# Encoder layer, dense attention's second pass: the output weight's rows scaled on GpSimd and VectorE, three copies moved to ScalarE, and pieces' results taken one sum sooner

## The chip, the cores and the metric

One Trainium2 chip, all 8 of its cores. Each core runs the same program on one sequence of the batch of 8, and the cores exchange nothing. The metric is the device time, in microseconds, of the slowest core. Fewer microseconds are better.

## The reference

One encoder layer on x (8, 4096, 1024). Cut to what matters here:

```
proj = rms_norm(x) @ w_in                     # -> group A (windowed), group B (latent)
o_a  = dilated_attention(...)                 # 8 heads of 64
s    = einsum('bqhd,bkhd->bhqk', q_b, k_b)    # 4 heads, 128 + 64 rotary columns
o_b  = softmax(s * 192**-0.5) @ v_b           # dense, all 4096 keys
mixed = concat([rms_norm(o_a, gout_a), rms_norm(o_b, gout_b)])
x = x + mixed @ w_out                         # w_out (1024, 1024)
x = x + cross_attention(rms_norm(x), rms_norm(mem)) @ w_mo
x = x + (silu(hf @ w_gate) * (hf @ w_up)) @ w_down
```

The two gains gout_a and gout_b are multiplied into the rows of w_out once (its eight blocks of 128 rows are called rows 0 to 7 below), and the result is kept in bfloat16 as the tile `wo`.

## The kernel before, in words

Everything is written out by hand, one instruction stream for each engine, with semaphores between them. The stages are: the input projection (to about 345 us), the windowed attention (to about 570 us), the dense attention (570 to 1338 us) and then, for each of 8 groups of 512 tokens, the output projection, the cross-attention and the feed-forward part (to the end).

Dense attention runs in two passes (`hp` 0 and 1) of two heads each. A pass first builds its queries, keys and values. TensorE fills 48 PSUM results, numbered k = 48 hp to 48 hp + 47, in turn into four banks. ScalarE copies out the even k, VectorE the odd k (`out_of_bank`), and TensorE may fill bank k only when k - 4 is copied (`bank_of`). In the second pass the denominators of the last sweep of the first pass, `D5(7)`, stand in TensorE's order behind k = 53.

Then come eight sweeps (q = 8 hp to 8 hp + 7), one for each block of 512 queries. A sweep has 32 key tiles (kt). For each, TensorE makes the scores (`S5`, lines 829 to 838) in one of three PSUM slots, ScalarE takes their exponential (line 1462), TensorE multiplies with the values (`PV5`, line 869), and VectorE adds the exponentials of tiles 2 to 28 up (lines 1866 and 1869, one addition of 128x1024 for a tile). At the end of a sweep VectorE joins its two sums (lines 1879 and 1881). `D5(q)` on TensorE, in the third pair of tiles of the next sweep, multiplies the last three tiles (line 848) and then the two parts of VectorE's sum (line 852) with ones, which gives the denominators. ScalarE takes their logarithm at line 1356. In sweeps 0 to 6 and 8 to 14 the sums lag behind the exponentials by up to 8 tiles before ScalarE has to wait for them (`ad`).

In sweep 8 VectorE also scales the eight rows of w_out: `gained_rows(c)` ahead of the sum of tile 6 + 2c (`ROWS_AT`). SyncE loads rows into two buffers `wof[0]` and `wof[1]`, and row c waits until row c - 2 is scaled. These loads start when the last of the 48 copies of the pass is done, and GpSimd's loads of w_mq and w_mo start at the same moment (lines 646 and 647).

From sweep 10 on, the first 512-token group's output projection and cross-attention are woven into the sweeps in pieces (`FIRST`, `FIRST_AT`): 8 pieces "o1" (line 927), 4 "PV6", 4 "o2" (line 972) and others. A piece takes one of the three slots, and VectorE takes the results of o1, PV6 and o2 out (`first_front` of `vector`, lines 1766 and 1780).

Of the kernel before, what the change touches and what calls it, by code (L numbers as in the profile page):

```python
# [5 lines left out]
F32 = mybir.dt.float32  # L6
# [111 lines left out]
def build():  # L118
# [150 lines left out]
    gmq = view(84736, [128, D], F32)  # L269
    wof = [view(88832, [128, D], F32), view(92928, [128, D], F32)]  # L270
    motok = view(88832, [128, 4, 512], BF16)
# [71 lines left out]

    ROWS_AT = {32 * 8 + 6 + 2 * c: c for c in range(8)}
    SQUARES_AT = {320 + 160 * n + (2, 3, 5, 6)[i]: (n, i) for n in range(2) for i in range(4)}
# [34 lines left out]
    def closed(q, m):  # L380

        return (q % 8 > 0 and m == 2) or (q, m) in FIRST_AT

    DVE_KT = 29
# [18 lines left out]
    def sync(e):  # L403
# [149 lines left out]
        for q in range(16):  # L553
            if q == 8:
                e.wait_ge(sem("mkv"), 6)
                e.wait_ge(sem("eA"), 48)
                e.wait_ge(sem("eD"), 48)
                for c in range(8):
                    if c > 1:
                        e.wait_ge(sem("wog"), c - 1)  # L560
                    e.dma_start(out=wof[c % 2], in_=w_out[:, c, :]).then_inc(sem("wof%d" % (c % 2)), 16)
                for tt in range(4):
                    load_x2(0, tt)
                e.dma_start(out=gmq, in_=bcast_row(g_memq)).then_inc(sem("gmq"), 16)
                e.dma_start(out=gff0, in_=bcast_row(g_ffn)).then_inc(sem("gmq"), 16)
            if q == 9:
                e.wait_ge(sem("obs0"), 80)
                load_mix(0)
            if q == 12:
                e.wait_ge(sem("obs1"), 80)  # L570
                load_mix(1)
            e.wait_ge(sem("ob"), q + 1)
            e.dma_start(out=ob_d[:, 2 * (q // 8):2 * (q // 8) + 2, blk512(q % 8)], in_=obst[q % 2]).then_inc(sem("obs%d" % (q % 2)), 16)
# [26 lines left out]
    def gpsimd(e):  # L600
# [42 lines left out]
        e.wait_ge(sem("mkv"), 6)  # L643
        e.wait_ge(sem("eA"), 48)
        e.wait_ge(sem("eD"), 48)
        e.dma_start(out=wmq, in_=w_mq).then_inc(sem("wm"), 16)
        e.dma_start(out=wmo, in_=w_mo).then_inc(sem("wm"), 16)


        e.wait_ge(sem("wbf"), 16 * 24)  # L650
        for J in range(176):
# [10 lines left out]
    def tensor(e):  # L662
# [129 lines left out]
        def bank_of(k):  # L792

            if k >= 4:
                e.wait_ge(sem("eA" if k % 2 == 0 else "eD"), (k - 4) // 2 + 1)
            elif k == 2:
                e.wait_ge(sem("ev"), 96)
            if k == 50:
                e.wait_ge(sem("nc5"), 8)
            return RAWB[k % 4]  # L800
# [54 lines left out]
        def PV5(q, g, t, part):  # L855
            G, kt = q * 16 + g, 2 * g + t
            if part == 0:
                if t == 0 and g == 0 and q >= 1:
                    e.wait_ge(sem("nc5"), q)
                if t == 0 and g == 0 and q % 8 == 0:  # L860
                    e.wait_ge(sem("eA"), 3 * q + 24)
                    e.wait_ge(sem("eD"), 3 * q + 24)
                if t == 0 and G >= 1:
# [43 lines left out]
        def first_front(kind, j):  # L907
# [12 lines left out]
            if kind == "o1":  # L920
                tt, w = j // 2, j % 2
                if j == 0:
                    e.wait_ge(sem("wog"), 8)
                    e.wait_ge(sem("mix"), 32)
# [76 lines left out]
        for hp in range(2):  # L1001
# [13 lines left out]
            for qb in range(8):  # L1015
# [10 lines left out]
                if hp == 1 and qb == 5:  # L1026
                    memory_values()
            e.wait_ge(sem("eA"), 24 * hp + 23)
            e.wait_ge(sem("eD"), 24 * hp + 23)
            e.wait_ge(sem("pel"), 48)  # L1030
# [173 lines left out]
    def scalar(e):  # L1204
# [218 lines left out]
        for hp in range(2):  # L1423
            for qb in range(8):
                k = 48 * hp + 2 * qb
                out_of_bank(k, qn[0][:, blk512(qb)], ps[RAWB[k % 4]])
                if hp == 1 and qb == 2:
                    reciprocals(7)
# [130 lines left out]
    def vector(e):  # L1559
# [237 lines left out]
        def gained_rows(c):  # L1797

            e.wait_ge(sem("wof%d" % (c % 2)), 16 * (c // 2 + 1))
            e.tensor_scalar(out=wo[:, c, :], in0=wof[c % 2], scalar1=gc[:, 5 + c:6 + c], scalar2=None, op0=ALU.mult).then_inc(sem("wog"), 1)  # L1800

        def first_squares(n, i):

            if i == 0:
                e.wait_ge(sem("mix"), 32 * (n + 1))
            if n == 1 and i == 0:
                e.wait_ge(sem("S6"), 4)
                e.wait_ge(sem("PV6"), 4)
            e.tensor_tensor(out=sq0[n][i], in0=mix[:, 2 * i:2 * i + 2, :], in1=mix[:, 2 * i:2 * i + 2, :], op=ALU.mult).then_inc(sem("msq"), 1)

# [14 lines left out]
        for hp in range(2):  # L1825
            for qb in range(8):
                k = 48 * hp + 2 * qb + 1
                out_of_bank(k, kn[0][:, blk512(qb)], ps[RAWB[k % 4]])
                if hp == 1 and qb == 6:
# [20 lines left out]
            for q in range(hp * 8, hp * 8 + 8):  # L1850
                for kt in range(2, DVE_KT):
                    g, t = kt // 2, kt % 2
                    own, P_ = accD[:, 1024 * t:1024 * t + 1024], PT5[(16 * q + g) % 4][:, t, :]
                    if kt == 2 and q >= 1:
                        e.wait_ge(sem("ah"), 2 * q - 1)
                    if (q, g + 1) in FIRST_AT and FIRST_AT[q, g + 1][0] in (("PV6",), ("o1", "o2"))[t]:
                        first_front(*FIRST_AT[q, g + 1])
# [36 lines left out]
        def front(n, k):  # L1894
            b = 32 * (n % 2)
            if k == 1 and n >= 2:
                inverse("rtm", n + 3, b, 8, "rcm", n - 1)
            if 9 <= k < 17:
# [8 lines left out]
            if 19 <= k < 23:  # L1907
                if k == 19:
                    inverse("rt1", n + 8, b + 8, 4, "rcn", 2 * n - 1)
                    e.wait_ge(sem("r1"), 8 * n + 8)  # L1910
# [20 lines left out]
            if 51 <= k < 55:  # L1931
                if k == 51:
                    inverse("rt2", n + 8, b + 12, 4, "rcn", 2 * n)
                    e.wait_ge(sem("gains"), 32)
# [133 lines left out]
```

## Time and profile before

| | |
|---|---|
| time, median of 3 runs | 2526.7 us (2525.74 to 2528.26) |
| the profiled execution's own time | 2529.66 us |
| its span on the slowest core, core 6 | 2528.1 us |
| spans of all cores | 2507.2 to 2528.1 us |
| TensorE matmul busy | 2446.6 us, 97% |
| VectorE busy | 1508.8 us, 60% |
| ScalarE busy | 1376.6 us, 54% |
| GpSimd busy | 239.3 us, 9% |

TensorE is busy nearly all the time, so what counts are the short stretches in which it sits idle and those in which its clock is lower. The slices of the profile show VectorE at its densest in the dense attention, with a busy share of 0.8 to 0.9 there.

### The profile page before, as it was taken

What the parts mean: (1) busy time and instruction counts of PE and PEld (TensorE: products, weight loads), DVE (VectorE), ACT (ScalarE), POOL (GpSimd) and SP (SyncE); (2) the same over time, 40 slices, a digit from 0 to 9 for tenths busy, and PEclk for the clock granted to TensorE, in tenths of its full rate; (3) what the DMA queues carried; (4) which work ended last, traced back from release to release, by engine and by line L of the source; (5) the groups of instructions that cost most, each with busy time, mean ns of one, the idle gap of its engine ahead of it and who ended that gap; (6) DMA issues with size and microseconds to landing.
All of it is one profiled execution on the core that took longest, in us unless ns stands there. A gap on an engine that the chain in (4) does not pass through costs nothing.

```text
span 2528.1 us, 48925 instructions; the slowest of 8 cores (2507.2 to 2528.1 us)
## 1 busy us (share of the span) xinstructions
PE 2446.6 (97%) x16728; PEld 1199.1 (47%) x16728; DVE 1508.8 (60%) x1857; ACT 1376.6 (54%) x1832; POOL 239.3 (9%) x403
## 2 busy tenths in 40 slices
PE   6999999999999998999999999999999999999998
PEld 2444444444555545444544444444444444444443
DVE  4666654656999986987894444453444544444442
ACT  4465557886999976878883333333333332333321
POOL 0000011110000000000001202021120211201020
PEclk9999999999999999999999999999999999999999
DMA  9755356557433315000007333242342424433251
GB/s 209 209 143 140 99 162 114 101 91 191 79 63 61 72 39 151 27 6 22 10 31 231 115 107 115 72 157 85 121 125 76 146 76 140 119 105 100 64 150 59
DMA packets 144569, 264.27 MB, mean 105 GB/s; under 512 B 60496, under 2 KB 93648, under 8 KB 142032
## 3 DMA queue, kind: packets, MB, share of 16 engines
q1 hardware_dynamic: 110560, 141.04, 19.9%
q0 software_dynamic: 33776, 120.09, 18.7%
q8 instruction: 150, 2.46, 0.4%
q14 instruction: 83, 0.68, 0.1%
HBM read 240.64 MB, written 65.54 MB: 121 GB/s over the span
## 4 chain that ended last, share of the span: by engine, by line
PE 85%; DVE 4%; ACT 4%; issue 4%; DMA 3%; DVEq 0%; SPq 0%; ACTq 0%; POOL 0%; POOLq 0%
PE psum L1193 12%; PE psum L1169 11%; PE psum L1178 10%; PE psum L706 8%; PE psum L869 6%; PE psum L1086 4%; PE psum L739 4%; PE psum L829 3%; PE psum L833 3%; PE psum L837 3%; PE psum L744 2%; ACT arena L1462 2%; PE psum L704 2%; PE psum L765 2%; PE psum L1102 2%
## 5 line engine op out<-in xcount | busy, mean ns | idle before, releaser
L1462 ACT ACTIVATE arena<-psum 128x1024 bf16<-128x1024 f32 x512 | 518.5, 1024 | 74.5 <-PE psum L838 45.3
L1869 DVE TENSOR_TENSOR arena<-arena 128x1024 f32<-128x1024 f32 x400 | 461.1, 1219 | 41.6 <-ACT arena L1462 41.2
L869 PE MATMUL psum<-arena 64*128 64x512 bf16 x2016 | 397.8, 376 | 0.1
L1551 ACT ACTIVATE arena<-psum 128x512 f32<-128x512 f32 x176 | 105.0, 596 | 463.7 <-PE psum L1169 463.5
L1178 PE MATMUL psum<-arena 128*128 128x512 bf16 x1408 | 333.6, 380 | 0.0
L1169 PE MATMUL psum<-arena 128*128 128x512 bf16 x1408 | 332.6, 379 | 0.5 <-ACT arena L1476 0.5
L1193 PE MATMUL psum<-arena 128*128 128x512 bf16 x1408 | 315.6, 379 | 0.0
L1959 DVE SCALAR_TENSOR_TENSOR arena<-arena,psum 128x512 f32<-128x512 f32 x176 | 121.0, 687 | 320.1 <-ACT arena L1551 318.7
L706 PE MATMUL psum<-arena 128*128 128x512 bf16 x960 | 216.6, 383 | 4.4 <-ACT arena L1232 3.9
L1178 PEld LDWEIGHTS psum<-arena 128*128 128x128 bf16 x1408 | 136.6, 98 | 159.0 <-issue 2.0
L1169 PEld LDWEIGHTS psum<-arena 128*128 128x128 bf16 x1408 | 136.2, 98 | 158.6 <-issue 0.9
L1371 ACT ACTIVATE arena<-arena 128x1024 bf16<-128x1024 f32 x96 | 101.0, 1052 | 201.5 <-DVE arena L1943 118.6
L829 PE MATMUL psum<-arena 64*128 64x512 bf16 x512 | 192.8, 377 | 14.6 <-ACT arena L1462 10.1
L1193 PEld LDWEIGHTS psum<-arena 128*128 128x128 bf16 x1408 | 133.8, 98 | 151.1
L1313 ACT ACTIVATE arena<-psum 128x896 bf16<-128x896 f32 (+2 forms) x192 | 169.3, 931 | 60.7 <-PE psum L744 60.6
L830 PE MATMUL psum<-arena 64*128 64x512 bf16 x512 | 193.6, 379 | 0.0
L838 PE MATMUL psum<-arena 64*128 64x512 bf16 x512 | 193.1, 377 | 0.0
L834 PE MATMUL psum<-arena 64*128 64x512 bf16 x512 | 192.8, 378 | 0.0
L837 PE MATMUL psum<-arena 64*128 64x512 bf16 x512 | 192.3, 376 | 0.0
L833 PE MATMUL psum<-arena 64*128 64x512 bf16 x512 | 191.7, 375 | 0.0
L656 POOL DMA_DIRECT2D arena<-wg_bf x176 | 94.7, 538 | 999.5 <-PE psum L1169 646.7
L1968 DVE SCALAR_TENSOR_TENSOR arena<-arena,psum 128x512 bf16<-128x512 f32 x176 | 120.8, 687 | 112.7 <-PE psum L1178 109.8
(196 smaller groups left out, 3389.4 us busy)
## 6 DMA issues: line engine op xcount, KB each, us to landing
arena<-wg_bf POOLq DMA_DIRECT2D x176, 256.0 KB, 3.0
arena<-wu_bf POOLq DMA_DIRECT2D x176, 256.0 KB, 3.0
arena<-x SPq DMA_DIRECT2D x64, 512.0 KB, 7.4
out<-arena SPq DMA_DIRECT2D x32, 512.0 KB, 2.9
lat_d<-arena SPq DMA_DIRECT2D x8, 1024.0 KB, 8.2
arena<-wd_bf SPq DMA_DIRECT2D x1, 5632.0 KB, 31.5
wg_bf<-w_gate POOLq DMA_DIRECT2D x7, 768.0 KB, 6.3
wu_bf<-w_up POOLq DMA_DIRECT2D x7, 768.0 KB, 6.3
```

What stands on the lines that cost most here:

```text
L706: ins = e.matmul(out=bank, lhsT=wi[n][:, c, c0:c0 + 128], rhs=hT[blk % 2][:, c, :], start=(c == 0), stop=(c == 7))
L829: e.matmul(out=ps[b], lhsT=kn[0][LO, ks], rhs=qn[0][LO, cs], start=True, stop=False)
L830: e.matmul(out=ps[b + 1], lhsT=kn[1][HI, ks], rhs=qn[1][HI, cs], start=True, stop=False).then_inc(sem("Sfirst"), 1)
L833: e.matmul(out=ps[b + 1], lhsT=kn[1][LO, ks], rhs=qn[1][LO, cs], start=False, stop=False)
L837: e.matmul(out=ps[b], lhsT=kpeT[LO, ks], rhs=qpe[hp][LO, cs], start=False, stop=True)
L838: e.matmul(out=ps[b + 1], lhsT=kpeT[HI, ks], rhs=qpe[hp][HI, cs], start=False, stop=True).then_inc(sem("S5"), 1)
L869: ins = e.matmul(out=ps[6 + i], lhsT=vtok[rows, kt, i * 128:(i + 1) * 128], rhs=PT5[G % 4][rows, t, i * 512:(i + 1) * 512], start=(kt == 0 ...
L1169: ins = e.matmul(out=ps[j % 2], lhsT=wgu[J % 3][:, 0, c, :], rhs=hgF[:, c, :], start=(c == 0), stop=(c == 7))
L1178: ins = e.matmul(out=ps[2 + j % 2], lhsT=wgu[J % 3][:, 1, c, :], rhs=hgF[:, c, :], start=(c == 0), stop=(c == 7))
L1193: ins = e.matmul(out=ps[6 + q % 2], lhsT=actT[jj][:, tt * 128:(tt + 1) * 128], rhs=wd[:, jj, blk512(half)], start=(jj == 0), stop=(jj == 21))
L1462: e.activation(out=PT5[G % 4][:, kt % 2, :], in_=psum[:, SLOT_OF[q, kt] % 3 * 1024:SLOT_OF[q, kt] % 3 * 1024 + 1024], func=AF.Exp, scale=S ...
L1869: e.tensor_tensor(out=own, in0=own, in1=P_, op=ALU.add).then_inc(sem("ad"), 1)
```

## The change

Four things change in the second pass.

- GpSimd scales rows 0 to 4, behind its loads of w_mq and w_mo. VectorE scales row 5 ahead of tile 10 and row 6 ahead of tile 20 of sweep 8, and row 7 ahead of tile 3 of sweep 9. Each row has a buffer of its own. Rows 0 to 3 are loaded once the memory tokens are turned (`mtr`), rows 4 to 7 when all 48 copies are done, and all of x's first group after rows 5 to 7 are scaled.
- ScalarE copies the banks k = 49, 51 and 53 too, which were VectorE's.
- VectorE takes the results of o1 and o2 ahead of the sum of the even tile before the pair, where it was the odd one.
- Three reciprocals count on one semaphore (`rcn`).

```
-    wof = [view(88832, [128, D], F32), view(92928, [128, D], F32)]
+    wof = [view(o_, [128, D], F32) for o_ in (34816, 38912, 88832, 92928, 24576, 98048, 102144, 106240)]
-    ROWS_AT = {32 * 8 + 6 + 2 * c: c for c in range(8)}
+    ROWS_AT = {32 * 8 + 10: 5, 32 * 8 + 20: 6, 32 * 9 + 3: 7}
+    def by_act(k):
+
+        return k % 2 == 0 or k in (49, 51, 53)
...
# SyncE
             if q == 8:
-                e.wait_ge(sem("mkv"), 6)
-                e.wait_ge(sem("eA"), 48)
-                e.wait_ge(sem("eD"), 48)
-                for c in range(8):
-                    if c > 1:
-                        e.wait_ge(sem("wog"), c - 1)
-                    e.dma_start(out=wof[c % 2], in_=w_out[:, c, :]).then_inc(sem("wof%d" % (c % 2)), 16)
-                for tt in range(4):
-                    load_x2(0, tt)
+                e.wait_ge(sem("mtr"), 2)
+                for c in range(4):
+                    e.dma_start(out=wof[c], in_=w_out[:, c, :]).then_inc(sem("wof0"), 16)
+                e.wait_ge(sem("eA"), ALL_A[1])
+                e.wait_ge(sem("eD"), ALL_D[1])
+                for c in range(4, 8):
+                    e.dma_start(out=wof[c], in_=w_out[:, c, :]).then_inc(sem("wof1"), 16)
                 e.dma_start(out=gmq, in_=bcast_row(g_memq)).then_inc(sem("gmq"), 16)
                 e.dma_start(out=gff0, in_=bcast_row(g_ffn)).then_inc(sem("gmq"), 16)
             if q == 9:
                 e.wait_ge(sem("obs0"), 80)
                 load_mix(0)
+                e.wait_ge(sem("wogD"), 3)
+                for tt in range(4):
+                    load_x2(0, tt)
...
# GpSimd, behind the loads of w_mq and w_mo
+        e.wait_ge(sem("wof0"), 64)
+        for c in range(5):
+            if c == 4:
+                e.wait_ge(sem("wof1"), 64)
+            e.tensor_scalar(out=wo[:, c, :], in0=wof[c], scalar1=gc[:, 5 + c:6 + c], scalar2=None, op0=ALU.mult).then_inc(sem("wog"), 1)
...
# TensorE
-                e.wait_ge(sem("eA" if k % 2 == 0 else "eD"), (k - 4) // 2 + 1)
+                e.wait_ge(sem(copied(k - 4)[0]), copied(k - 4)[1])
...
-                    e.wait_ge(sem("wog"), 8)
+                    e.wait_ge(sem("wog"), 5)
+                    e.wait_ge(sem("wogD"), 3)
...
# ScalarE
                 out_of_bank(k, qn[0][:, blk512(qb)], ps[RAWB[k % 4]])
+                if by_act(k + 1):
+                    out_of_bank(k + 1, kn[0][:, blk512(qb)], ps[RAWB[(k + 1) % 4]])
...
# VectorE
         def gained_rows(c):
 
-            e.wait_ge(sem("wof%d" % (c % 2)), 16 * (c // 2 + 1))
-            e.tensor_scalar(out=wo[:, c, :], in0=wof[c % 2], scalar1=gc[:, 5 + c:6 + c], scalar2=None, op0=ALU.mult).then_inc(sem("wog"), 1)
+            e.wait_ge(sem("wof1"), 64)
+            e.tensor_scalar(out=wo[:, c, :], in0=wof[c], scalar1=gc[:, 5 + c:6 + c], scalar2=None, op0=ALU.mult).then_inc(sem("wogD"), 1)
...
+            if n == 0 and i == 0:
+                e.wait_ge(sem("wog"), 5)
...
-                out_of_bank(k, kn[0][:, blk512(qb)], ps[RAWB[k % 4]])
+                if not by_act(k):
+                    out_of_bank(k, kn[0][:, blk512(qb)], ps[RAWB[k % 4]])
...
-                    if (q, g + 1) in FIRST_AT and FIRST_AT[q, g + 1][0] in (("PV6",), ("o1", "o2"))[t]:
+                    if t == 0 and (q, g + 1) in FIRST_AT and FIRST_AT[q, g + 1][0] in ("PV6", "o1", "o2"):
                         first_front(*FIRST_AT[q, g + 1])
...
-                inverse("rtm", n + 3, b, 8, "rcm", n - 1)
+                inverse("rtm", n + 3, b, 8, "rcn", 3 * n - 3)
```

## Rows read from the trace of the kernel before

**Rows 1.** Cores: span and mean granted TensorE clock of core 0.

```profile
core 0: 2525.6 us, clock 0.993
```

**Rows 2.** TensorE's timeline, 926 to 936 us: start, duration, idle before.

```profile
926.67 1.89 PE L789 MATMUL psum<-arena 128*128 128x512 bf16 x8 [0.22 <-ACT arena L1348]
931.43 0.84 PE L789 MATMUL psum<-arena 128*128 128x512 bf16 x2 [2.87 <-DVE arena L1742]
...
935.71 6.64 PE L789 MATMUL psum<-arena 128*128 128x512 bf16 x30
```

**Rows 3.** VectorE's timeline there: the end of sweep 7.

```profile
929.46 1.23 DVE L1881 TENSOR_TENSOR arena<-arena 128x1024 bf16<-128x1024 f32 x1
```

**Rows 4.** ScalarE's timeline there.

```profile
936.02 1.02 ACT L1356 ACTIVATE arena<-psum 128x1024 f32<-128x1024 f32 x1 [6.79 <-PE psum L852]
```

**Rows 5.** A stretch: PE, PEld, DVE, ACT, POOL busy, then granted clock.

```profile
1018.00:1020.00 2.00, 2.00 (x11) 0.70 (x12) 0.72 (x1) 1.59 (x2) 0.00 (x0) 0.50 0.00 0
```

**Rows 6.** VectorE's timeline, sweep 8.

```profile
970.85 2.36 DVE L1866 TENSOR_TENSOR arena<-arena 128x1024 f32<-128x1024 bf16 x2 [5.08 <-ACT arena L1462]
...
986.77 0.75 DVE L1800 TENSOR_SCALAR arena<-arena 128x1024 bf16<-128x1024 f32 x1 [5.41 <-DMA arena<-w_out]
987.43 2.35 DVE L1869 TENSOR_TENSOR arena<-arena 128x1024 f32<-128x1024 f32 x2
```

**Rows 7.** TensorE's timeline, sweep 8: first scores, then line 852.

```profile
965.52 0.37 PE L829 MATMUL psum<-arena 64*128 64x512 bf16 x1 [0.55 <-DVE arena L1742]
...
1016.60 1.57 PE L852 MATMUL psum<-arena 128*128 128x512 bf16 x4 [3.17 <-DVE arena L1881]
```

**Rows 8.** VectorE's waits, 900 to 1340 us: sum, times, longest.

```profile
DVE arena L1869 <- ACT arena L1462: 25.6, 18, 3.6
...
DVE arena L1800 <- DMA arena<-w_out: 6.6, 2, 5.4
```

**Rows 9.** TensorE's timeline, sweep 0: first scores, then line 852.

```profile
623.77 0.37 PE L829 MATMUL psum<-arena 64*128 64x512 bf16 x1 [0.17 <-issue]
...
664.27 1.04 PE L852 MATMUL psum<-arena 128*128 128x512 bf16 x4
```

**Rows 10.** VectorE's timeline, sweep 0.

```profile
628.89 2.36 DVE L1866 TENSOR_TENSOR arena<-arena 128x1024 f32<-128x1024 bf16 x2 [4.45 <-ACT arena L1462]
631.17 28.47 DVE L1869 TENSOR_TENSOR arena<-arena 128x1024 f32<-128x1024 f32 x25
...
661.07 1.23 DVE L1881 TENSOR_TENSOR arena<-arena 128x1024 bf16<-128x1024 f32 x1
```

**Rows 11.** GpSimd's timeline at its first copy, 340 to 345 us.

```profile
343.09 3.60 POOL L615 COPY arena<-arena 128x4096 bf16<-128x4096 bf16 x1 [292.69 <-PE psum L706]
```

**Rows 12.** VectorE's timeline, the same stretch.

```profile
343.84 3.40 DVE L1630 TENSOR_TENSOR arena<-arena 128x512 bf16<-128x512 f32 x1
```

**Rows 13.** VectorE's line 1630: duration ns, min/median/max.

```profile
L1630 DVE TENSOR_TENSOR arena<-arena x24: 692/692/3396, 79.5 to 343.8; 128x512 bf16<-128x512 f32 x24
```

**Rows 14.** SyncE's queue, 965.5 to 966.6 us.

```profile
965.84 0.82 SPq L561 DMA_DIRECT2D arena<-w_out  x2
```

**Rows 15.** GpSimd's timeline, 966 to 968 us.

```profile
966.86 0.54 POOL L647 DMA_DIRECT2D arena<-w_mo  x1
```

**Rows 16.** DMA queues, 966 to 971 us: packets, MB, share (q1 SyncE's).

```profile
q1 hardware_dynamic: 195, 0.74, 53.5%
```

**Rows 17.** DMA queues, 972 to 979 us (q0 GpSimd's).

```profile
q0 software_dynamic: 153, 1.14, 103.4%
```

**Rows 18.** DMA queues, 980.5 to 983.5 us.

```profile
q0 software_dynamic: 61, 0.50, 79.3%
q1 hardware_dynamic: 58, 0.24, 20.8%
```

**Rows 19.** TensorE's waits, 900 to 1340 us: sum, times, longest.

```profile
PE psum L829 <- ACT arena L1462: 9.1, 14, 1.9
...
PE psum L829 <- DVE arena L1766: 2.3, 3, 0.9
```

More of the change, by code:

```diff
@@ L382, in closed, with copied @@
         return (q % 8 > 0 and m == 2) or (q, m) in FIRST_AT
+    def by_act(k):
+        return k % 2 == 0 or k in (49, 51, 53)
+    def copied(k):
+        same = sum(by_act(k_) == by_act(k) for k_ in range(k + 1))
+        return ("eA" if by_act(k) else "eD"), same
+    ALL_A, ALL_D = [copied(k)[1] for k in (46, 94)], [copied(k)[1] for k in (47, 95)]
     DVE_KT = 29
@@ L643, in gpsimd @@
         e.wait_ge(sem("mkv"), 6)
-        e.wait_ge(sem("eA"), 48)
-        e.wait_ge(sem("eD"), 48)
+        e.wait_ge(sem("eA"), ALL_A[1])
+        e.wait_ge(sem("eD"), ALL_D[1])
         e.dma_start(out=wmq, in_=w_mq).then_inc(sem("wm"), 16)
         e.dma_start(out=wmo, in_=w_mo).then_inc(sem("wm"), 16)
+        e.wait_ge(sem("wof0"), 64)
[3 more added lines that the diff above has]
+            e.tensor_scalar(out=wo[:, c, :], in0=wof[c], scalar1=gc[:, 5 + c:6 + c], scalar2=None, op0=ALU.mult).then_inc(sem("wog"), 1)
         e.wait_ge(sem("wbf"), 16 * 24)
@@ L860, in PV5 @@
                 if t == 0 and g == 0 and q % 8 == 0:
-                    e.wait_ge(sem("eA"), 3 * q + 24)
-                    e.wait_ge(sem("eD"), 3 * q + 24)
+                    e.wait_ge(sem("eA"), ALL_A[q // 8])
+                    e.wait_ge(sem("eD"), ALL_D[q // 8])
                 if t == 0 and G >= 1:
@@ L1027, in tensor @@
                     memory_values()
-            e.wait_ge(sem("eA"), 24 * hp + 23)
-            e.wait_ge(sem("eD"), 24 * hp + 23)
+            e.wait_ge(sem("eA"), ALL_A[hp] - 1)
+            e.wait_ge(sem("eD"), ALL_D[hp] - 1)
             e.wait_ge(sem("pel"), 48)
@@ L1908, in front @@
                 if k == 19:
-                    inverse("rt1", n + 8, b + 8, 4, "rcn", 2 * n - 1)
+                    inverse("rt1", n + 8, b + 8, 4, "rcn", 3 * n - 2)
                     e.wait_ge(sem("r1"), 8 * n + 8)
@@ L1932, in front @@
                 if k == 51:
-                    inverse("rt2", n + 8, b + 12, 4, "rcn", 2 * n)
+                    inverse("rt2", n + 8, b + 12, 4, "rcn", 3 * n - 1)
                     e.wait_ge(sem("gains"), 32)
```

## The prediction

> **What bounds the kernel now.** I read the page first: TensorE's matmuls are busy for 97% of the span, so an edit on VectorE, ScalarE or GpSimd can only matter where TensorE waits for one of them, or runs slower behind such a wait. Then the list of cores: all eight have the same waits in the dense attention, and core 6 ends last, with core 0 2.5 us ahead of it [rows 1]. The waits of TensorE from 900 to 1340 us are short. Beside 9.1 us for ScalarE there are 2.3 us for VectorE's line 1766 [rows 19], and two single waits that the timelines place: 2.87 us at 928.6 [rows 2] and 3.17 us at 1013.4 [rows 7]. The reader is to see that both of them stand behind VectorE, and that the second is only the end of a longer loss. From the first scores to line 852 sweep 8 takes 1016.60 - 965.52 = 51.1 us, where sweep 0, the same work, takes 664.27 - 623.77 = 40.5 us [rows 7, 9]. The difference of 10.6 us is VectorE's. Its chain from the first sum to the end of line 1881 takes 33.4 us in sweep 0 (661.07 + 1.23 - 628.89, [rows 10]). In sweep 8 it carries eight rows of w_out at a pitch of 0.67 us (986.77 to 987.43, [rows 6]), together 5.4 us, and 6.6 us of waiting for their loads [rows 8]: 970.85 + 33.4 + 5.4 + 6.6 = 1016.3, which is when TensorE is let go.
>
> **Part 1, the three bank copies.** TensorE's pair for k = 53 waits for the copy of k = 49. VectorE makes that copy only after the sums of sweep 7, whose last instruction ends at 929.46 + 1.23 = 930.69 [rows 3]. ScalarE has nothing to do for 6.79 us before its line 1356 [rows 4], so three copies more cost nothing there. If that cover were gone they would cost under 0.6 us each. With the copy made at about 927.5, k = 53 follows k = 52 at once: 2 matmuls, then the 6 of line 848, at 0.216 us each (30 matmuls in 6.5 us, [rows 2]), and all are done at about 930.1. What is late next is line 1881 itself, which line 852 needs: it goes from 930.8 to 931.65. Before, the stream behind it began at 935.71 [rows 2]. The gain is **4.0 us**. Bounds: where a core's clock had not dropped behind the wait, it is 2.87 + 10 matmuls less the same 10 and less the new wait of 0.65, about 2.3 us; 4.1 at most. Core 6 is at the upper end.
>
> **Part 2, the rows.** In sweep 8 VectorE keeps two rows, 1.3 us, in place of 5.4 us. Row 7 moves into sweep 9. There VectorE has work for 33.4 + 1.1 (line 1751) + 0.7 us in a sweep of 37.5, so it is hidden. Two new costs take the place.
>
> First, GpSimd's five rows. The trace shows what a GpSimd instruction does to VectorE: an addition with both inputs in SBUF took 3.40 us where it takes 0.69, and ended just after the GpSimd copy that had begun before it [rows 11 to 13]. All sums of a sweep are of that kind, so each of GpSimd's rows holds one sum up for as long as it lasts. (The Trainium skill, "SBUF — State Buffer", "Who interferes with whom", says that a VectorE instruction with two SBUF inputs contends with a GpSimd instruction that reads SBUF, and that the second to issue blocks fully. The trace agrees; if they shared bandwidth instead, the sum would be about 2 us lower.) GpSimd starts at 966.86 + 0.54 = 967.4 [rows 15]. The first sum comes only at 970.85 [rows 6], so 3.45 us of it are free, and with T for one row VectorE loses b = 5T - 3.45. T isn't in the trace. Its copy of 4096 elements took 3.60 us [rows 11], 0.88 ns for one, so 0.9 us is the lower end, and 3.6 us, as if size did not count, the upper. I take 1.1, near the lower end, since a row has a quarter of the elements, with wider ones: b = 2.0. (The skill's "GPSIMD Engine Reference", 3.1, gives 1.03 cycles per element for one-input bodies and about 2.6 for two; by these b would be 1.0 or 7.6.)
>
> Second, the loads. Rows 0 to 3 are asked for at about 946 and have 20 us of idle queues. Rows 4 to 7 are asked for from 965.84 on, as rows 0 and 1 were [rows 14]. VectorE comes to tile 10 at 970.85 + 8 sums of 1.14 + the part of b ahead of it, about 981. Of the first two rows, 1.05 MB, 0.74 MB were through by 971 with SyncE's queue alone on the engines [rows 16], so 0.31 MB, the rest, came in the microsecond up to 972; GpSimd's loads, asked for before 967 [rows 15], had no packet until 971 and then had the engines to themselves [rows 17]. If four rows in the queue hold them off as two did, all are there at 972 + 1.05 / 0.31 = 975.4, and VectorE waits for nothing: **W = 0**, which I take.
>
> Then line 1881 ends at 970.85 + 33.4 + 1.3 + 2.0 + 0.2 = 1007.8 (the 0.2 is by how much the same sum fell short above), TensorE would be ready at 965.52 + 40.5 = 1006.0, and line 852 starts at 1007.9, not 1016.6: **8.7 us**. Behind the 3.17 us wait TensorE was granted half its clock, 1.2 GHz, for at least the 2 us from 1018 to 1020 [rows 5], about 1 us of work lost. The wait left over is 1.9 us, and I count **1.0 us** for the clock, with 0 to 1.5 as bounds.
>
> **Part 3, results a sum sooner.** Three waits for line 1766 add up to 2.3 us [rows 19], and one sum is 1.14 us, more than each of them, so they vanish. At a piece that is not finished VectorE now waits with a sum behind it, about 1 us each time. That is hidden: it still waits 25.6 us in all for ScalarE at its sums [rows 8]. TensorE's next limit is ScalarE, so I take **2.0 us**, with -1 to 2.6 as bounds. x's first group, loaded some 35 us later, is first needed by o1 in sweep 10 and stays hidden. The shared semaphore costs nothing.
>
> **Sum.** 4.0 + 8.7 + 1.0 + 2.0 = 15.7 us. The profiled execution took 2529.66 (span 2528.1 and 1.6 around it) and would take 2514.0. The median is 3.0 lower, so 2526.7 - 15.7 = **2511.0 us**. Core 0 gains about 14 and stays about 1 us ahead.
>
> **Rivals.**
> A. Rows 6 and 7 queue behind w_mq. For: a row of w_out asked for at 976 came only 10.45 us later, and once both queues flow they take turns packet by packet, 61 to 58 [rows 18]. From 972 the last 1.05 MB, 256 packets at 19 a microsecond, would last until about 985, and VectorE would stand at tile 10 for 4.2 us; 6.3 us if they wait for both loads to end. Against: the order seen at 966 to 971. Time 2515.2 to 2517.3. (The skill's "DMA: Bandwidth & Descriptors", "Queues, rings and completion order", has each engine go round the queues with work, a packet of descriptors at a time. By that rule the rows share from the start, and this rival holds.)
> B. A GpSimd row takes 2 to 3 us. For: it multiplies and converts, where the copy only moved. Then b = 6.5 to 11.5, and the time is 2515.5 to 2520.5.
> C. Slower: GpSimd's rows are so long that the lock costs more than all edits give. Without b the sum is 17.7, so this needs 5T - 3.45 above 17.7, T = 4.2 us; with T = 5.5 the time is 2526.7 - 17.7 + 24.0 = 2533. Against: four times the elements took 3.6 us.
> D. The edits don't reach TensorE, as if the first wait were replaced by one as long and sweep 8 stayed bound otherwise. Against: in sweep 0 the same work shows no such bound. About 2526.
>
> **How the numbers follow.** The forecast has 0.60, A 0.20, B 0.10, D 0.04, C 0.03; 0.03 is for A and B together, 2520 to 2525. The forecast's own bounds give 2508 (T = 0.9, no clock loss, all of part 3) to 2514.5. The range must also reach over A and the lower part of B: **2508 to 2519 us**. 0.2% is 5.1 us, about what a measurement here can tell from no change. Faster by more: 0.60 + 0.20 + 0.10 and 0.01 of the mix, 0.91. Within it: D and 0.01 of the mix, 0.05. Slower: C and the last 0.01, 0.04.
>
> **What would show it.** After the change TensorE's wait before k = 53 is gone, and one of about 0.65 us stands before line 852 of sweep 7. GpSimd shows five instructions of about 1.1 us, four from 967 on (less 4 us by then), and sums of over 2 us beside them. VectorE has no wait for w_out. Line 852 of sweep 8 starts 42.4 us after the sweep's first scores. No TensorE wait names line 1766. Wrong would be made of it by a wait for w_out before tile 10 (A), GpSimd rows over 2 us (B, C), or a lower clock that still comes.

## The result, and the profile after

The changed kernel takes 2521.3 us (median of 14 runs, the lowest 2518.9); the kernel before, run beside it, 2528.3. The ratio is 0.997, 95% interval 0.9962 to 0.9978. That is 7.6 us or 0.3% faster, 7.0 by the two medians. The forecast was 15.7 us and the range ended at 2519, so the sign was right and the size was not: less than half of the gain came. Here and below the ratios leave out runs in which a die (cores 0 to 3 or 4 to 7) showed a disturbed clock, the medians are of all runs, and a mean span is taken over the cores of the undisturbed dies.

The profiled execution took 2523.06 us, with a span of 2521.4 on core 7. First the cores of after: span and mean granted TensorE clock.

```profile
core 0: 2517.3 us, clock 0.993
...
core 3: 2506.3 us, clock 0.997
...
core 7: 2521.4 us, clock 0.992
```

The cores lie 15 us apart. Most of that is there before the stretch that matters here: the first scores of sweep 8 come between 954.2 and 963.9 us. In sweep 8 another spread is added, and it will turn out to be one wait.

**Where the first gain came.** TensorE's timeline on core 7, where [rows 2] had the 2.87 us wait, and ScalarE's in the same stretch:

```profile
929.09 2.32 PE L806 MATMUL psum<-arena 128*128 128x512 bf16 x10 [0.23 <-ACT arena L1366]
931.25 1.46 PE L865 MATMUL psum<-arena 128*128 128x512 bf16 x6
933.23 1.04 PE L869 MATMUL psum<-arena 128*128 128x512 bf16 x4 [0.53 <-DVE arena L1904]
934.11 6.64 PE L806 MATMUL psum<-arena 128*128 128x512 bf16 x30
```

```profile
928.84 3.30 ACT L1360 CAST arena<-psum 128x512 bf16<-128x512 f32 x6
934.43 1.02 ACT L1374 ACTIVATE arena<-psum 128x1024 f32<-128x1024 f32 x1 [2.28 <-PE psum L869]
```

Line 806 was 789, 869 was 852, 1904 was 1881, 1374 was 1356. The wait before the bank is gone, and one of 0.53 us for the last sum stands before line 869. ScalarE has copied in what was idle time (6.79 us in [rows 4], 2.28 now). From the start of that stream of projections (929.09 here) to line 1374 it takes 5.34 us on every core to 0.02; before, it took 7.7 to 10.2, mean 8.8, and 9.35 on core 6.

**Where the second did not come.** VectorE's timeline in sweep 8 of core 7, which answers to [rows 6]; line 1889 was 1866 and 1892 was 1869 (sums), line 1820 was 1800 (a row of w_out):

```profile
969.25 2.74 DVE L1889 TENSOR_TENSOR arena<-arena 128x1024 f32<-128x1024 bf16 x2 [5.08 <-ACT arena L1482]
971.92 8.57 DVE L1892 TENSOR_TENSOR arena<-arena 128x1024 f32<-128x1024 f32 x6
986.38 0.75 DVE L1820 TENSOR_SCALAR arena<-arena 128x1024 bf16<-128x1024 f32 x1 [5.89 <-DMA arena<-w_out]
987.05 12.27 DVE L1892 TENSOR_TENSOR arena<-arena 128x1024 f32<-128x1024 f32 x10
999.25 0.74 DVE L1820 TENSOR_SCALAR arena<-arena 128x1024 bf16<-128x1024 f32 x1
999.91 10.29 DVE L1892 TENSOR_TENSOR arena<-arena 128x1024 f32<-128x1024 f32 x9
...
1011.70 1.23 DVE L1904 TENSOR_TENSOR arena<-arena 128x1024 bf16<-128x1024 f32 x1
```

The reader is to look for what is between the groups. After eight sums VectorE stands for 5.89 us ahead of row 5, at its wait for `wof1`; before, the sweep had such waits of 6.6 us on core 6 [rows 8]. The wait has been moved, not removed. The other cores show 4.2 to 7.4 us (mean 5.6), where before they showed 1.9 to 7.6 (mean 4.5). TensorE's timeline in the same sweep:

```profile
963.92 0.37 PE L846 MATMUL psum<-arena 64*128 64x512 bf16 x1 [0.55 <-DVE arena L1762]
...
989.53 0.58 PE L846 MATMUL psum<-arena 64*128 64x512 bf16 x1 [2.79 <-ACT arena L1482]
...
1013.07 1.87 PE L869 MATMUL psum<-arena 128*128 128x512 bf16 x4 [3.17 <-DVE arena L1904]
```

From the first scores to line 869 it is 49.15 us here. The forecast was 42.4, and before it was 51.1 on core 6 [rows 7]. Measured from the first scores to line 1374 (line 1356) the eight cores average 50.5 us after and 50.75 before: the part meant to bring most of the gain brought 0.2 us. The wait of 3.17 us at the end is as long as before. A second one of 2.79 us is new: TensorE waits for ScalarE, which waited for VectorE's sums, which waited for the loads. Behind it the clock falls. Stretches of core 7: busy PE, PEld, DVE, ACT, POOL, then the granted clock.

```profile
986.00:988.00 2.00, 0.74 (x8) 0.26 (x5) 1.62 (x2) 0.00 (x0) 1.56 (x1) 1.00 0.50 205
988.00:990.00 2.00, 0.47 (x4) 0.35 (x6) 2.00 (x2) 1.02 (x1) 2.00 (x1) 0.72 0.00 0
990.00:992.00 2.00, 2.00 (x12) 0.70 (x10) 2.00 (x3) 1.56 (x2) 0.89 (x1) 0.50 0.00 0
```

TensorE was busy 1.21 of 4 us; from 990 on it works again, at 0.50, 1.2 GHz.

**Why VectorE waits.** SyncE's queue and GpSimd's timeline on core 7, then the DMA queues from 966 to 970, from 972 to 979 and from 980 to 983 us (q1 is SyncE's, q0 GpSimd's):

```profile
944.79 1.77 SPq L568 DMA_DIRECT2D arena<-w_out  x4
964.24 2.81 SPq L572 DMA_DIRECT2D arena<-w_out  x4
```

```profile
964.72 0.55 POOL L658 DMA_DIRECT2D arena<-w_mq  x1 [46.77 <-DVE arena L1762]
965.26 0.54 POOL L659 DMA_DIRECT2D arena<-w_mo  x1
965.82 14.18 POOL L666 TENSOR_SCALAR arena<-arena 128x1024 bf16<-128x1024 f32 x4
986.44 4.45 POOL L666 TENSOR_SCALAR arena<-arena 128x1024 bf16<-128x1024 f32 x1 [6.43 <-DMA arena<-w_out]
```

```profile
q1 hardware_dynamic: 252, 0.96, 88.1%
q0 software_dynamic: 2, 0.02, 1.9%
...
q0 software_dynamic: 125, 0.92, 73.8%
q1 hardware_dynamic: 127, 0.47, 23.0%
...
q0 software_dynamic: 60, 0.49, 78.2%
q1 hardware_dynamic: 62, 0.25, 22.4%
```

Up to 970 SyncE's queue has the engines to itself, as [rows 16] had it. From then on the two queues take turns, 127 packets to 125, and since a packet of w_mq is twice as large, the rows get a third of the bytes and under a quarter of the engines' time. The time from issue to landing, for the first two of SyncE's line 572 (rows 4 and 5) and for the last two (rows 6 and 7):

```profile
DMA to landing us min/median/max: 5.9/6.4/6.9
DMA to landing us min/median/max: 14.8/17.8/20.7
```

Issued at 964.2, 964.6, 965.1 and 965.6, the four landed at about 970.1, 971.5, 979.9 and 986.3. (Which load a landing belongs to is taken from the order of issue. It fits the bytes: by 972 SyncE's queue had moved 1.16 MB, and two rows are 1.05.) So row 5 had by this reading been there for 9 us when VectorE came to it at 980.5. The edit has it wait for `wof1` at 64, the count of all four loads (each adds 16), and so does GpSimd's row 4. The wait has two halves: the shared engines made the last load late, and the common count made row 5 wait for it. Row 6 was first needed at about 999 and row 7 at 1014, when both lay there. No run tried a count for each row with the loads left where they were.

GpSimd also shows that its row is not 1.1 us: min/median/max are 2.85, 4.27 and 4.45.

**The third gain.** From one sweep's logarithm (line 1374) to the next it took, for sweeps 9 to 15, 45.5, 50.3, 49.1, 41.9, 45.5 and 44.7 us; before, 46.3, 51.9, 49.2, 42.1, 45.5 and 45.2. The difference is 3.3 to 3.4 us on every core. TensorE waits for no piece's result any more; VectorE now waits for pieces, as forecast (after, 900 to 1340 us: sum, times, longest):

```profile
DVE arena L1786 <- PE psum L945: 4.0, 6, 1.2
...
DVE arena L1800 <- PE psum L990: 2.1, 4, 0.7
```

### The profile page after: what moved, and what is told of

Its sections match the earlier page's. It is cut to its first block, busy times and chain, and to the rows that moved or that the text cites. A ratio compares the mean times of both kernels' runs of the same rounds, so it can differ in the third digit from the quotient of the medians.

```text
span 2521.4 us, 48919 instructions; the slowest of 8 cores (2506.3 to 2521.4 us)
## 1 busy us (share of the span) xinstructions
PE 2445.6 (97%) x16728; PEld 1199.3 (48%) x16728; DVE 1505.4 (60%) x1849; ACT 1378.0 (55%) x1835; POOL 257.4 (10%) x408
## 4 chain that ended last, share of the span: by engine, by line
PE 86%; ACT 4%; DMA 3%; issue 3%; DVE 3%; SPq 0%; DVEq 0%; ACTq 0%; POOL 0%; POOLq 0%
PE psum L1211 12%; PE psum L1187 11%; PE psum L1196 10%; PE psum L723 8%; PE psum L886 7%; PE psum L1104 4%; PE psum L756 4%; PE psum L846 3%; PE psum L854 3%; PE psum L850 3%; ACT arena L1482 2%; PE psum L761 2%; PE psum L721 2%; PE psum L782 2%; PE psum L1120 2%
```

## The experiments

The theory to be tested: the second part's gain went into a wait for rows 4 to 7, which share the DMA engines with w_mq and w_mo (rival A of the prediction), and the rest stands. Its rival: GpSimd's rows, 2.85 to 4.45 us instead of 1.1, hold VectorE up, and the wait for the load only covers what the lock would cost anyway.

Nine kernels ran, three of them twice, in three groups of four, each group on one chip beside the kernel before. The chips grant different clocks. On the first the kernel before takes 2527.8 us and both dies run at a mean clock of 0.995. On the second it takes 2546.5, with cores 0 to 3 at 0.983 and the upper die, cores 4 to 7, at 0.988. On the third two cores of a die have a lower clock in many runs, and the mean spans are compared. The differences of mean spans below are good to 0.7 to 1.4 us (95%).

**Part 1 alone.**

```
+        return k % 2 == 0 or k in (49, 51, 53)
...
+                if by_act(k + 1):
+                    out_of_bank(k + 1, kn[0][:, blk512(qb)], ps[RAWB[(k + 1) % 4]])
```

> The kernel before with the first part of the change alone: ScalarE copies banks 49, 51 and 53. In the trace of the changed kernel the stretch from the first score multiplication of the second half's first projection to the table-switching logarithm took 5.34 us on all cores, against a mean of 8.78 us before. Theory 1 (this part works by itself, and the three parts add up): 3.4 us faster, at the most 4.0, so a ratio of 0.9984 to 0.9987. Theory 2 (the part only pays once VectorE is also freed of the rows, because the time comes back in sweep 8): 0 to 1 us faster.

Measured: 2523.5 us, ratio 0.999 [0.998, 0.9999]. The cores' mean span went from 2519.1 to 2516.2 us, 2.9 less. This is theory 1, a little under its 3.4.

**Part 3 alone.**

```
-                    if (q, g + 1) in FIRST_AT and FIRST_AT[q, g + 1][0] in (("PV6",), ("o1", "o2"))[t]:
+                    if t == 0 and (q, g + 1) in FIRST_AT and FIRST_AT[q, g + 1][0] in ("PV6", "o1", "o2"):
```

> The kernel before with the third part alone: VectorE takes the results of PV6, o1 and o2 pieces a sum sooner. The intervals between the ends of sweeps 9 to 15 were together about 3.4 us shorter in the changed kernel; the prediction gave 2.0. Theory 1 (the intervals are this edit's): 3.0 to 3.5 us faster, ratio about 0.9987. Theory 2 (the intervals shrank because other edits changed who is late): 2.0 us or less.

Measured: 2523.55 us, ratio 0.9985 [0.9975, 0.9995]; mean span 2516.0, 3.1 less. Theory 1. TensorE's waits on core 0, 900 to 1340 us, show where the forecast fell short (sum, times, longest):

```profile
PE psum L829 <- ACT arena L1462: 9.6, 12, 3.4
```

No wait names line 1766 or line 1780, for which core 0 waited 2.3 and 0.4 us before. Of the 9.6 us for ScalarE one wait is 3.4 long, so the eleven others have 6.2; before, core 0 had fourteen of them, 7.5 us in all and none over 1.0.

**Parts 1 and 3 together**, that is the change without its rows.

> Both parts without the second: the rows stay on VectorE in sweep 8, eight of them through two buffers. Theory 1 (the rows' edit gave nothing, since its wait for the loads and the slowed sums took what VectorE saved): 6.5 to 7 us faster than before, the same as the whole change within 1 us. Theory 2 (the rows' edit brought some of its 8.7 us and the other parts less than their stretches show): 3 to 5 us faster than before, so 2 to 4 us slower than the whole change.

Measured: 2520.8 us, ratio 0.9974 [0.9964, 0.9985]; mean span 2513.3, 5.8 less, against 2.9 and 3.1 for the parts. They add up. And 2520.8 is the time of the whole change (2521.3). This is theory 1: as it was made, the rows' part is worth nothing that can be measured.

**The two loads later.** The change in full, with GpSimd's loads moved behind the landing of rows 4 to 7, and so also behind GpSimd's first four rows:

```
-        e.dma_start(out=wmq, in_=w_mq).then_inc(sem("wm"), 16)
-        e.dma_start(out=wmo, in_=w_mo).then_inc(sem("wm"), 16)
         e.wait_ge(sem("wof0"), 64)
         for c in range(5):
             if c == 4:
                 e.wait_ge(sem("wof1"), 64)
+                e.dma_start(out=wmq, in_=w_mq).then_inc(sem("wm"), 16)
+                e.dma_start(out=wmo, in_=w_mo).then_inc(sem("wm"), 16)
```

> The whole change, with GpSimd's two loads of w_mq and w_mo issued only when rows 4 to 7 of the output weights have landed, instead of beside them. Theory 1 (rows 4 to 7 came late because two queues' loads shared the DMA engines): VectorE's wait for rows, 5.9 us on core 7 and 4.2 to 7.4 us on the others, goes to under 1 us, and the kernel is 5 to 6 us faster than the changed kernel, 2515 to 2517 us. Theory 2 (GpSimd's scaling holds VectorE up, and the wait for the rows would be filled by another): the wait goes but the end of sweep 8 stays within 1.5 us, 2520 to 2522 us. Theory 3 (the four rows take their time alone): the wait stays at 4 us or more.

Measured: 2512.5 us (2511.6 to 2514.3), ratio 0.9944 [0.9932, 0.9957]. That is 6.6 us below the changed kernel by the two ratios and 8.8 by the two medians, which are from different sets of runs: what theory 1 asked for, and a little more. VectorE in sweep 8, TensorE's line 867 (869 of after), and the DMA queues from 970 to 976 us, all on core 0:

```profile
966.50 2.36 DVE L1887 TENSOR_TENSOR arena<-arena 128x1024 f32<-128x1024 bf16 x2 [5.04 <-ACT arena L1480]
968.78 8.57 DVE L1890 TENSOR_TENSOR arena<-arena 128x1024 f32<-128x1024 f32 x6
977.27 1.60 DVE L1818 TENSOR_SCALAR arena<-arena 128x1024 bf16<-128x1024 f32 x1
978.79 11.43 DVE L1890 TENSOR_TENSOR arena<-arena 128x1024 f32<-128x1024 f32 x10
...
1002.61 1.23 DVE L1902 TENSOR_TENSOR arena<-arena 128x1024 bf16<-128x1024 f32 x1
```

```profile
1003.98 1.04 PE L867 MATMUL psum<-arena 128*128 128x512 bf16 x4 [2.02 <-DVE arena L1902]
```

```profile
q1 hardware_dynamic: 352, 1.25, 51.3%
```

No wait for a row is left. The four rows landed 5.4 to 8.7 us after issue, with SyncE's queue alone on the engines. From the first scores (961.17) to line 867 it takes 42.8 us: the forecast had 42.4. From logarithm 7 to logarithm 8 all eight cores take 73.45 to 73.51 us, where after they took 78.1 to 81.8 and before 76.9 to 83.5. So the spread of the cores in this stretch was this wait; the ends of the cores still lie 12.4 us apart (2498.8 to 2511.2). Theory 2 and theory 3 fall.

Two of the six sums took 2.05 us here and the other four 1.21. So a scaling on GpSimd held one instruction of VectorE up for 0.84 us, not for its own length.

**The two loads later in the kernel before.**

```
+        e.wait_ge(sem("wof0"), 64)
+        e.wait_ge(sem("wof1"), 64)
         e.dma_start(out=wmq, in_=w_mq).then_inc(sem("wm"), 16)
         e.dma_start(out=wmo, in_=w_mo).then_inc(sem("wm"), 16)
```

> The kernel before with its two loads of w_mq and w_mo issued after the last row has landed, and nothing else. It asks whether the loads' order is worth anything without the change. Theory 1 (the sharing of the queues only matters where rows 4 to 7 are asked for at the same moment and needed at a fixed time; in the kernel before two buffers pace the rows, and VectorE's 1.9 to 7.6 us of waits for them have only a part in the end of sweep 8): 0 to 4 us faster than before, so most of the 8 us between the changed kernel and the one with the later loads is the edit's own. Theory 2 (the loads' order is the whole gain, with either way of scaling): 7 us or more faster than before.

Measured, on the second chip: 2539.8 against 2546.5 us, ratio 0.9978 [0.9969, 0.9987], 5.6 us by the ratio. It lies between the theories, and its interval, 3.3 to 7.9 us, reaches into both, so neither is decided. On cores 3, 4 and 7 no row is waited for, on the others for 0.2 to 1.0 us. So nearly all of the waits that VectorE had before go away by two lines, without moving a row.

**The rows' part alone, with the two loads later** (parts 1 and 3 undone):

> The kernel before with the second part alone (five rows to GpSimd, three later on VectorE, four loads earlier), and the two loads later; the first and third parts undone. It prices the rows' edit without the collision of the loads. Theory 1 (the parts add up: 14.1 us of the kernel with the loads later, less 6.8 of the first and third): 7 to 7.5 us faster than before, of which 5.6 us are the loads' order alone, so the rows' edit itself is worth 1.5 to 2 us and not 8.7. Theory 2 (the edit brings the predicted 8.7 us once the loads are out of its way, on top of the 5.6): 12 us or more faster than before.

Measured, on the third chip: mean span 2510.3 us over 12 dies, against 2518.4 over 14 of the kernel before: 8.1 us less, 7.2 to 9.0 by its 95% interval. This is near theory 1 and excludes theory 2. (The ratio of whole runs, 0.9937 [0.9902, 0.9971], has unlike clocks in it and by itself would exclude neither.) With 5.8 us for parts 1 and 3 it makes 13.9; the kernel with all of them gave 13.6 on this chip (2504.8) and 13.0 on the first. Of the 8.1 some 5.6 are the order of the loads, which leaves about 2.5 for moving the rows. The two parts of that difference were measured on different chips, and the 5.6 alone is uncertain by 2.3, nearly as much as the difference. VectorE's chain in sweep 8 says 1.5: from its first sum to its last it takes 38.8 us with eight rows and no wait (970.40 to 1007.96 + 1.23, the kernel before with its loads later) and 37.3 with two rows and GpSimd beside it (966.50 to 1003.84).

**What GpSimd's rows cost.** In the kernel with the loads later, its five scalings left out, so rows 0 to 4 aren't scaled:

> The kernel with the two loads later, and GpSimd's five scalings left out (rows 0 to 4 of the output weights are not scaled; their loads stay). It prices what GpSimd's instructions cost VectorE. In that kernel's trace sweep 8's row sum still waits 2.0 us for VectorE's last sum, and VectorE's six sums from 968.8 took 8.57 us where six later ones take 6.9, a row 1.60 us where the next took 0.75: 2.5 us in all. Theory 1 (the 2.5 us are the whole price and the wait is theirs): the wait goes to under 0.3 us and the kernel is 1.5 to 2.5 us faster than with the scalings, 2510 to 2511 us. Theory 2 (a full block over 17.2 us of GpSimd's work is hidden somewhere): 8 us or more faster. Theory 3 (the loads' traffic slows VectorE, not GpSimd): no change.

Measured, on the second chip: 2535.2 us, ratio 0.9961 [0.9948, 0.9974], mean span of the upper die 2516.3. It has no partner with the scalings on that chip, so this run alone decides nothing on the price. It was run again beside one, on the third:

> The kernel with the two loads later, once more, beside the ones that it is to be compared with. The kernels of the call before ran on a chip on which cores' granted clock lay at 0.81 for 10 to 15 us between 970 and 990 us, where on the first chip it was 1.00. Theory 1: against the kernel before the ratio is again 0.994 to 0.995. Theory 2 (on a chip that gives less clock part of the gain is taken back): 0.995 to 0.997.

Measured: mean span 2504.8 us over 13 dies, 13.6 less than before, 0.9946 of it. That is theory 1, on dies whose clock was undisturbed; what a chip with less clock takes back is not tested by it. The ratio over whole runs, 0.993 [0.9898, 0.9963], has the unlike clocks in it.

> The five scalings on GpSimd left out (rows 0 to 4 unscaled), beside the kernel with them. Theory 1 (their contention delays the row sum of sweep 8 by 2.0 us): 1.5 to 2.5 us faster than with them. Theory 2 (the time comes back in a lower clock, as on the second chip, where the stretch from one logarithm to the next was 73.4 to 73.7 us on the upper die, as long as the 73.5 us with the scalings on the first): the same within 0.7 us.

Measured: mean span 2502.4 us over 11 dies, 2.4 us less than with the scalings. From logarithm 7 to 8 the undisturbed cores take 71.3 to 71.4 us against 73.5 to 74.3. Theory 1: what GpSimd's rows take from VectorE (the lock, in the prediction's word) costs 2 to 2.5 us, all of it on the path. VectorE's timeline on core 5 of the run on the second chip, to be held against that of core 0 above:

```profile
970.86 6.89 DVE L1888 TENSOR_TENSOR arena<-arena 128x1024 f32<-128x1024 f32 x6
977.67 0.74 DVE L1816 TENSOR_SCALAR arena<-arena 128x1024 bf16<-128x1024 f32 x1
978.34 11.48 DVE L1888 TENSOR_TENSOR arena<-arena 128x1024 f32<-128x1024 f32 x10
```

Six sums take 6.89 us instead of 8.57, and the row 0.74 instead of 1.60: 2.5 us in all, beside some 12.4 us of GpSimd's scalings (17.2 less the 4.8 before the first sum).

**A copy in place of each scaling** (rows 0 to 4 are left without their gain):

```
-            e.tensor_scalar(out=wo[:, c, :], in0=wof[c], scalar1=gc[:, 5 + c:6 + c], scalar2=None, op0=ALU.mult).then_inc(sem("wog"), 1)
+            e.tensor_copy(out=wo[:, c, :], in_=wof[c]).then_inc(sem("wog"), 1)
```

> The kernel with the two loads later, and on GpSimd a plain copy with a change of type in place of each scaling (rows 0 to 4 are left without their gain). It asks whether the kind of the instruction decides its length and how much it holds VectorE. Theory 1 (the copy is the form that holds VectorE for all its length, as GpSimd's copy in the kernel before did to an addition): each VectorE instruction in the stretch waits for a copy, and VectorE loses 4 us or more if the copy takes 1 us or more for a row; 2 to 15 us slower than with scalings. Theory 2 (copy and scaling behave alike): 2.8 to 4.3 us each, the same time within 1 us. Theory 3 (the copy is about 1.1 us, the length the prediction took, and holds VectorE little): 1 to 2 us faster.

Measured, on the second chip: 2533.2 us, ratio 0.9954 [0.9941, 0.9967]; upper die 2517.1, against 2516.3 without any instruction there. GpSimd and VectorE on core 4:

```profile
963.88 3.99 POOL L664 CAST arena<-arena 128x1024 bf16<-128x1024 f32 x4 [46.01 <-DVE arena L1760]
...
973.86 1.52 POOL L664 CAST arena<-arena 128x1024 bf16<-128x1024 f32 x1
```

```profile
970.99 7.73 DVE L1890 TENSOR_TENSOR arena<-arena 128x1024 f32<-128x1024 f32 x6
978.64 0.74 DVE L1818 TENSOR_SCALAR arena<-arena 128x1024 bf16<-128x1024 f32 x1
```

Theory 3, as far as the length goes: a copy is 1.0 us alone, a scaling of the same row 2.85. Four copies end before VectorE's first sum; the fifth cost the sums 0.84 us (7.73 less 6.89). Whether the kernel is 1 to 2 us faster than with scalings stays open, as no kernel with scalings ran on that chip.

**All rows on VectorE, in its gap.** Eight rows loaded at the earlier point into eight buffers, scaled in the wait before sweep 8's first sum; GpSimd scales none:

```
+            if hp == 1:
+                e.wait_ge(sem("wof0"), 128)
+                for c in range(8):
+                    gained_rows(c)
+                e.wait_ge(sem("wogD"), 8)
```

> All eight rows loaded at the earlier point, ahead of GpSimd's two loads, and scaled by VectorE in the 5.0 us in which it waits for sweep 8's first exponentials; GpSimd scales none. Theory 1 (what matters is when the rows lie in SBUF, and VectorE's gap is free): eight rows at 0.75 us take 6.0 us, the first sum starts about 1 us late, sweep 8 loses its three rows and its 2.5 us of contention, and its row sum does not wait for VectorE; from the first score multiplication to the logarithm it takes 42 us against 44.0 with the loads later, so 1.5 to 2.5 us faster than that kernel, 2510 to 2511 us. Theory 2 (the four more loads at the earlier point delay the second half's other loads, or rows land after 961 us): the projections or the gap grow by 3 us or more, and the kernel is no faster than the changed one, 2520 us.

Measured, on the second chip: 2534.8 us, ratio 0.9956 [0.9942, 0.997]; upper die 2516.6, as without GpSimd's rows. Again it had no partner there, and ran beside one on the third:

> VectorE scales all eight rows in its gap, beside the kernel with the two loads later. In its trace on the second chip the eight rows took 5.38 us of a gap of 5.0, and no row sum in sweep 8 waited for VectorE. Theory 1: 1.5 to 2 us faster than the kernel with the two loads later. Theory 2 (what VectorE frees there TensorE does not use, since its clock falls in the stretch): the same within 1 us.

Measured: mean span 2502.3 us over 8 dies, 2.5 less than the kernel with the loads later and 16.1 less than before; the lowest run is 2506.0, against 2510.8 and 2526.3. The ratio over whole runs is 0.9898 [0.9843, 0.9954]. Theory 1, with a little more than it gave, though the interval of the 2.5 is 1.3 us wide to either side. VectorE and line 860 (869 of after) on core 6:

```profile
955.94 5.38 DVE L1809 TENSOR_SCALAR arena<-arena 128x1024 bf16<-128x1024 f32 x8
961.56 2.36 DVE L1879 TENSOR_TENSOR arena<-arena 128x1024 f32<-128x1024 bf16 x2 [0.24 <-DVE arena L1809]
963.84 28.46 DVE L1882 TENSOR_TENSOR arena<-arena 128x1024 f32<-128x1024 f32 x25
```

```profile
996.35 1.04 PE L860 MATMUL psum<-arena 128*128 128x512 bf16 x4
```

The eight rows fill the gap of 5 us, and 25 sums follow without a break. From the first scores (955.77) line 860 comes after 40.6 us and waits for nothing: sweep 0's time, 40.5 [rows 9]. This is the best of the versions that scale all rows: 16.1 us faster than before, where the changed kernel was 7.6. It is also the simpler one.

## Why the prediction was wrong

**The step that failed** is "If four rows in the queue hold them off as two did, all are there at 972 + 1.05 / 0.31 = 975.4, and VectorE waits for nothing: **W = 0**". It read an order out of one stretch [rows 16, 17], two rows against two loads, and made a rule of it: who asks first goes first. That stretch could not show such a rule. SyncE's two rows were through by 972 and a third could not yet be asked for, so for all but the last microsecond only one queue had packets to send. After the change the four rows had the engines alone only until 970; then the queues took turns packet by packet, as [rows 18] had already shown. Rival A, which had 0.20, worked out that the rows would last until about 985; the last one landed at 986.3. Its price of 4.2 to 6.3 us matches the 4.2 to 7.4 us found. The Trainium skill's rule that the prediction quoted beside it ("DMA: Bandwidth & Descriptors", "Queues, rings and completion order"), that each engine goes round the queues with work, agrees with the trace from 970 on (127 packets to 125); before 970 SyncE's queue was alone. The two loads later gave the time back.

W was also not looked at row by row. The prediction let VectorE's row 5 wait until all four rows are there, as the edit does. By the trace's landings a count of its own would have let row 5 go at 971.5, beside the same loads; that W would then have been 0 is an estimate from those landings, and no run shows it.

Held against what it replaced, the second part's 8.7 us was 4.1 for rows that leave the sweep, plus 6.6 of waits in the kernel before, less 2.0 for the lock. The rows' 4.1 held. W was not 0 but 5.6 on the mean. The waits taken away were 4.5 on the mean: the 6.6 were core 6's, and the prediction's "all eight have the same waits" hid that they go from 1.9 to 7.6. The lost VectorE time was 3.0 us on core 7, not 2.0. The sum is 4.1 + 4.5 - 5.6 - 3.0 = 0.0, and 0.2 was measured.

**The other steps.**
- Part 1: right in mechanism and place. 4.0 us were forecast for core 6, where the stretch went from 9.35 to 5.34 us. As a mean over cores it is 3.4 in the stretch and 2.9 in the time.
- GpSimd's row: T = 1.1 was wrong; it is 2.85 us alone and up to 4.45 beside sums. The estimate came from a copy, and a copy of the row does take 1.0: that it is scaled makes the difference. Rival B named it, but its price (6.5 us and up) did not come: the lock took 2.5 us, near the 2.0 assumed. That the term came out near is luck, two errors cancelled: the row is longer than I took it to be, and it holds a sum up for much less than its own length. Of the sums beside it the longest took 2.06 us where the GpSimd instruction took over 4, while the copy of [rows 11] held an addition until it ended. So the full block that the prediction quoted from the Trainium skill ("SBUF — State Buffer", "Who interferes with whom") is borne out for the copy of [rows 11] and not for the scaling.
- The clock: the 1.0 us was counted as saved. The clock still falls, now also at 988 to 992 behind the new wait. With the loads later line 867 takes 1.04 us for its four matmuls where after it took 1.87, yet core 0 of that kernel was granted 0.50 from 1005 to 1007; with the rows in the gap the interval behind is 37.5 us on all cores. From logarithm 8 to logarithm 9 the cores' mean was 38.5 us before, 37.8 after and 37.8 with the loads later, so some 0.6 us of the 1.0 came.
- Part 3: 2.0 forecast, 3.3 measured in the intervals and 3.1 in the time. I counted the 2.3 us of waits for line 1766, not the 0.4 for line 1780, and took off for new ones. The waits for ScalarE shrank too, because ScalarE's exponentials wait for TensorE's scores, which stood behind the same results; that chain is my reading of the two lists of waits and was not tried by itself.

**The sum.** With W at 0 by experiment, the same instructions, with the two loads issued later, give 14.2 us by the ratio (0.9944 of 2527.8) and 13.0 by the mean spans, against a forecast of 15.7. So the one step on the loads holds some 7 of the 8.7 us that were missed. Rival C had the other sign and did not come near.

What stays open: how the first microseconds go, in which SyncE's queue had the engines alone up to 970 although GpSimd's loads were issued at 965 (that SyncE's packets held them off is not the whole of it: w_mq's first packet came 5.1 us after its issue here, 2.3 us with the loads later on core 0, when no other packet moved, and 1.3 us on core 5 without GpSimd's rows, beside a busy queue of SyncE); and how much of the difference between the chips is in the clock in sweep 8, where cores of the second chip were granted 0.81 for 6 to 15 us at a time between 977 and 1009 in all four kernels that ran there.

## What to carry to other kernels

A load that must be there at a fixed time is judged by everything asked for in the same microseconds, on all queues: put the loads that nobody needs yet behind it. Where a wait for a load is to vanish by starting it sooner, work out the case in which the queues share, and see whether the consumer would still stand. Let a consumer wait for the load that it reads, not for a count that later loads share: here the row stood ready for 9 us by the trace. And before work goes to a second engine, look for a gap of its own engine: the eight rows took 5.4 us where VectorE waited 5.0 anyway, and TensorE lost nothing by it.

## What was not expected of the hardware

- Two queues with work alternate packet by packet (127 to 125), whatever the packets' size, so the queue with packets half as large got 0.47 MB where the other got 0.92.
- A scaling of 128x1024 float32 to bfloat16 with a per-partition factor takes GpSimd 2.85 us, a copy of the same data 1.0.
- GpSimd's scalings slowed VectorE's work by 2.5 us over some 12.4 us side by side (two sums of 2.05 us among sums of 1.21, and a row of 1.60 instead of 0.74), and were slowed themselves from 2.85 to 4.3 us.
- The first packet of a load that GpSimd issued came between 1.3 us (core 5 without GpSimd's rows) and 6.1 us after its issue (core 6 with the rows in the gap).
